# Expert chunks fetched one by one between output chunks, layer 1's squares piece by piece, and the first two column tiles behind a norm side by side

## What was changed

Layer 1's four early expert chunks are issued before the output chunks 2, 4 and 6 and behind the last one, in place of all four before output chunk 1. Layer 1's squares wait for one piece of the residual each, in place of all eight. In three places (`kv0`/`kv1` of both layers, `fa 0`/`fg 0` of the dense channel mixer) the first two column tiles are computed side by side, piece by piece, in the two banks. Where layer 0 begins, the roundings of the first chunks stand at other pieces.

```diff
--- before.py
+++ after.py
@@ -534,10 +534,10 @@
 
             total = len(CHUNK)
             for c in range(total):
-                if c == CHUNK[("out", 1, 1)]:
-
-                    sp.wait_ge(chunk_used, CHUNK[("gate", 1, 7, 2)] + 1)
-                    for i in range(4):
+                for i in range(3):
+                    if c == CHUNK[("out", 1, 2 * i + 2)]:
+
+                        sp.wait_ge(chunk_used, CHUNK[("gate", 1, 7, 2)] + 1)
                         fetch_first(i)
                 if c >= RAW:
 
@@ -552,7 +552,7 @@
                         sp.wait_ge(sc_ready, sum(len(UNITS[i]) for i in range(L + 1)))
                         sp.dma_start(wsT[:], A["wsT"][L]).then_inc(layer_landed, 16)
                         sp.dma_start(bsp[:], A["bsp"][L]).then_inc(layer_landed, 16)
-
+            fetch_first(3)
             sp.wait_ge(chunk_used, total)
             sp.dma_start(iota[:], A["iota"]).then_inc(const_landed, 16)
             sp.dma_start(rc[:], A["rc"]).then_inc(const_landed, 16)
@@ -640,6 +640,18 @@
                     mm = mm3(b[:, 0:ntok], wh[:, cols], wl[:, cols], xh[:, k, 0:ntok], xl[:, k, 0:ntok],
                              k == 0, k == nk - 1)
                 mm.then_inc(signal, 1)
+
+            def column_pair(keys, xh, xl, wait_x):
+
+                ws = [weights(key) for key in keys]
+                bs = [bank(key) for key in keys]
+                for k in range(KD):
+                    pe.wait_ge(x_lo, wait_x[k])
+                    cols = slice(k * P, (k + 1) * P)
+                    for (wh, wl), b in zip(ws, bs):
+                        mm = mm3(b[:], wh[:, cols], wl[:, cols], xh[:, k, :], xl[:, k, :], k == 0, k == KD - 1)
+                        if k == KD - 1:
+                            mm.then_inc(chunk_used, 1)
 
             def stat_bank():
 
@@ -720,9 +732,8 @@
 
                 xw = [xl_seen + k + 1 for k in range(KD)]
                 xl_seen += KD
-                column_tile(("kv0", L), ah, al, KD, TOK, wait_x=xw)
-                for t in ("kv1", "kr"):
-                    column_tile((t, L), ah, al, KD, TOK)
+                column_pair((("kv0", L), ("kv1", L)), ah, al, xw)
+                column_tile(("kr", L), ah, al, KD, TOK)
                 for t in ("q0", "q1", "q2"):
                     column_tile((t, L), ah, al, KD, nq)
                 for i in range(4):
@@ -923,8 +934,11 @@
                     k0 = 0
                     for g, ng in enumerate(FF_GROUPS):
                         for k in range(k0, k0 + ng):
-                            column_tile(("fa", k), ah, al, KD, TOK, wait_x=xw if k == 0 else None)
-                            column_tile(("fg", k), ah, al, KD, TOK)
+                            if k == 0:
+                                column_pair((("fa", 0), ("fg", 0)), ah, al, xw)
+                            else:
+                                column_tile(("fa", k), ah, al, KD, TOK)
+                                column_tile(("fg", k), ah, al, KD, TOK)
                             if k < 2 * KD:
                                 mod_chunk()
                             if k in (KD + 2, 2 * KD + 2):
@@ -1130,9 +1144,11 @@
                         nc.scalar.activation(dst[:, k, lo:hi], t16[:, k, lo:hi], ACT.Identity,
                                              bias=modT[:, s, 24 * which + k:24 * which + k + 1]).then_inc(x_hi, 1)
 
-            def pre_squares():
+            def pre_squares(of_residual):
 
                 for k in range(KD):
+                    if of_residual:
+                        act.wait_ge(res_ready, n.next(res_ready))
                     nc.scalar.activation(t16[:, k, :], hres[:, k, :], ACT.Square).then_inc(sq_ready, 1)
 
             def round_e(it, c):
@@ -1155,16 +1171,15 @@
                 nq = live(L)
                 if L == 0:
                     act.wait_ge(xt_landed, 16)
-                    pre_squares()
+                    pre_squares(False)
                     copy_rows(0)
                     root(TOK, 1.0 / D, 0)
                     copy_rows(1)
                     act.wait_ge(par_landed, 32)
                     round_to(0)
-                    affine_hi(0, TOK, ah, (3, 6))
+                    affine_hi(0, TOK, ah, (1, 6))
                 else:
-                    act.wait_ge(res_ready, n.next(res_ready, KD))
-                    pre_squares()
+                    pre_squares(True)
                     root(TOK, 1.0 / D, 0)
                     copy_rows(2 * VECS - 2)
                     copy_rows(2 * VECS - 1)
@@ -1563,7 +1578,7 @@
                     dve.wait_ge(par_landed, 32)
                     modulation(0, 0, 16)
                     dve.wait_ge(xt_landed, 16)
-                modulated(0, TOK, ah, al, (2, 5, 8) if L == 0 else ())
+                modulated(0, TOK, ah, al, (1, 2, 8) if L == 0 else ())
                 if L:
                     modulation(1, 16, 48)
```

## The program it belongs to

```python
for layer in range(DEPTH):
    ...
    a_lat = modulate(rms_norm(h_lat, g_pre_t), sh_t, sc_t)
    a_ctx = modulate(rms_norm(h_ctx, g_pre_t), csh_t, csc_t)
    y_lat, y_ctx = token_mixer(a_lat, a_ctx, ...)      # w_in, three branches, gates, w_out
    h_lat = h_lat + gt_t * rms_norm(y_lat, g_post_t)
    ...
    f_lat_in = modulate(rms_norm(h_lat, g_pre_f), sh_f, sc_f)
    ...
    if layer % 2 == 0:
        f = swiglu(tokens, ffn_w13[idx], ffn_w2[idx])
    else:
        f = moe_swiglu(tokens, router_w[idx], moe_w13[idx], moe_w2[idx])
    h_lat = h_lat + gt_f * rms_norm(f_lat, g_post_f)
```

## The kernel as it stood

| | before |
|---|---|
| time, median of 3 runs | 2568.89 us (2568.54 to 2573.36) |
| profiled execution: its time / its span | 2565.24 us / 2563.4 us |
| PE busy | 2413.9 us (94%) |
| DVE busy | 1755.0 us (68%) |
| ACT busy | 1385.1 us (54%) |
| chain that ended last, by engine | PE 85%, DVE 9%, ACT 3%, issue 1%, DMA 1% |
| mean granted PE clock | 0.968 of full speed |

### One profiled run, no edit

How to read it: one execution, slowest core, us unless ns; L and a number is a source line. 1 busy time by engine, 2 the same in 40 slices (tenths; PEclk the granted TensorE clock), 3 DMA queues, 4 the chain that set the end, 5 groups by cost and what they waited for, 6 DMA issues and landing times.

```text
span 2563.4 us, 32159 instructions
## 1 busy us (share of the span) xinstructions
PE 2413.9 (94%) x12058; PEld 1946.4 (76%) x12058; DVE 1755.0 (68%) x1806; ACT 1385.1 (54%) x1455; POOL 46.1 (2%) x87
## 2 busy tenths in 40 slices
PE   6989999998999997877988999999999999999997
PEld 3757778875787884756886788888888888888886
DVE  3569753426333334778655989898889888888886
ACT  3366343333222222565545677777777777777775
POOL 0001000001000000000000000000000000000000
PEclk8989999999999998988998999999999999999998
DMA  7245223345434333313462889999999999989894
GB/s 269 76 131 186 66 91 105 109 157 190 139 107 140 99 100 114 99 42 103 148 236 99 335 351 368 351 366 350 367 342 369 356 361 352 364 343 373 339 373 178
DMA packets 104679, 579.36 MB, mean 226 GB/s; under 512 B 11920, under 2 KB 13840, under 8 KB 54800
## 3 DMA queue, kind: packets, MB, share of 16 engines
q1 hardware_dynamic: 93072, 536.21, 56.8%
q0 software_dynamic: 11520, 41.95, 4.7%
HBM read 577.06 MB, written 1.05 MB: 226 GB/s over the span
## 4 chain that ended last, share of the span: by engine, by line
PE 85%; DVE 9%; ACT 3%; issue 1%; DMA 1%; SPq 0%; DVEq 0%; ACTq 0%
PE bank L616 25%; PE bank L618 25%; PE bank L617 25%; DVE cacc L1534 2%; PE bank L679 2%; PE bank L986 1%; PE bank L778 1%; DVE rstd L1475 1%; PE bank L1051 1%; PE bank L798 1%; DVE t L1490 1%; PE bank L654 1%; DVE al L1496 1%; DVE wlo L1455 1%; DMA mod_s<-in_mod 1%
## 5 line engine op out<-in xcount | busy, mean ns | idle before, releaser
L1756 DVE TENSOR_TENSOR elo<-eraw,ehi 128x2048 fp32r<-128x2048 f32 x388 | 884.9, 2287 | 136.3 <-ACT ehi L1143 135.1
L1143 ACT CAST ehi<-eraw 128x2048 fp32r<-128x2048 f32 x388 | 741.3, 1914 | 253.7 <-PE bank L618 249.8
L1455 DVE TENSOR_TENSOR wlo<-raw,whi 128x1024 fp32r<-128x1024 f32 x220 | 269.5, 1225 | 309.8 <-ACT whi L1099 308.0
L616 PE MATMUL bank<-ah,whi 128*128 128x512 f32 (+1 forms) x1088 | 399.9, 368 | 23.9 <-DVE al L1496 15.6
L616 PE MATMUL bank<-ehi,xgh 128*128 128x512 f32 x1024 | 405.8, 396 | 1.5 <-DVE xgl L1762 1.2
L617 PE MATMUL bank<-elo,xgh 128*128 128x512 f32 x1024 | 399.6, 390 | 0.0
L618 PE MATMUL bank<-ehi,xgl 128*128 128x512 f32 x1024 | 399.4, 390 | 0.0
L617 PE MATMUL bank<-al,whi 128*128 128x512 f32 (+1 forms) x1088 | 391.1, 359 | 0.0
L618 PE MATMUL bank<-ah,wlo 128*128 128x512 f32 (+1 forms) x1088 | 390.9, 359 | 0.0
L1099 ACT CAST whi<-raw 128x1024 fp32r<-128x1024 f32 x220 | 229.2, 1042 | 129.4 <-PE bank L618 117.3
L616 PEld LDWEIGHTS bank<-ah,whi 128*128 128x128 f32 x1088 | 208.3, 191 | 70.3 <-DVE al L1496 17.5
(11 more groups left out here) (270 smaller groups left out, 2778.7 us busy)
## 6 DMA issues: line engine op xcount, KB each, us to landing
eraw<-in_moe SPq DMA_DIRECT2D x388, 1024.0 KB, 4.9
raw<-in_dense SPq DMA_DIRECT2D x220, 512.0 KB, 3.5
mod_b<-in_mod POOLq DMA_DIRECT2D x48, 512.0 KB, 5.3
mod_a<-in_mod POOLq DMA_DIRECT2D x32, 512.0 KB, 4.2
mod_s<-in_mod SPq DMA_DIRECT2D x16, 512.0 KB, 12.9
hres<-in_xT SPq DMA_DIRECT2D x1, 2048.0 KB, 8.1
wsT<-in_wsT SPq DMA_DIRECT2D x2, 512.0 KB, 3.6
out_h<-hres SPq DMA_DIRECT2D x2, 512.0 KB, 3.0
```

What stands on the lines that cost most here:

```text
L616: pe.matmul(dst, wh, xh, start=first, stop=False, skip_group_check=True)
L1143: nc.scalar.copy(ehi[c % ESPLIT][:], eraw[c % ERAW][:]).then_inc(e_hi, 1)
L1455: dve.tensor_tensor(wlo[c % SPLIT][:], raw[c % RAW][:], whi[c % SPLIT][:].bitcast(F32), ALU.subtract).then_inc(w_lo, 1)
L1756: dve.tensor_tensor(elo[c % ESPLIT][:], eraw[c % ERAW][:], ehi[c % ESPLIT][:].bitcast(F32), ALU.subtract).then_inc(e_lo, 1)
```

## Timing with the edit

Faster: a run takes 1.4% less time than it did.

The kernel after took 2529.15 us (median of 6 runs, 2527.08 to 2541.16) against 2568.59 us before (median of 6): 39.4 us less, a ratio of 0.9855 with a 95% interval of 0.9833 to 0.9876. The profiled execution of after has a span of 2526.0 us, 37.4 less than the one of before.

What follows compares the result with a forecast made beforehand. PE was taken to bound the whole kernel, so gains came only where PE waits: 12.5 (output stage) + 11 (squares) + 11.5 (pairs) = 35 us, 2569 - 35 = 2534 us, range 2526 to 2545.

Steps and rivals of the forecast that it cites:

- The output stage of layer 1: Layer 1's output stage: output chunk 1 issued ahead of the experts comes early; 11 us plus 1.5 us, together 12.5 us.
- 11 us for the wait: Layer 1's output stage: PE's 11.2 us wait for the last merged piece goes, taken as 11 us.
- 1.5 for matmuls that no longer start at the lower clock: Layer 1's output stage: matmuls no longer start at the lower clock after the idle stretch, 1.5 us more.
- the later expert chunks would just fit between output chunks: Layer 1's output stage: two output chunks with one expert chunk, 2 MB in 6.6 us of PE work, just fit.
- The squares before layer 1: Reciprocal to last square before layer 1: 28.3 us against 16.5 before the dense mixer; 11 of the 11.8 us gained.
- the modulation chunks might take some of it back: Squares before layer 1: later modulation chunks may take a little of the 11.8 us difference, leaving 11.
- The pairs: Three column pairs: 5 us in layer 0, 4 before the dense mixer, 2.5 in layer 1; together 11.5 us.
- the rest (`wlo`) of the third chunk does come late: Layer 1's pair: DVE has modulation work first, so the third chunk's rest comes late; gain 2.5 us.
- The fear that the pairs run at half clock throughout: All three pairs: PE stays at half clock, 8 x 2.6 us, some 4 us lost in each; slower overall 0.02.
- The forecast's time of 2577 us for that course: Whole kernel: half-clock pairs, late output chunks and modulation chunks holding the squares end near 2577 us; slower 0.02.
- the expert stage behind would shift: Expert stage behind layer 1's output: it only shifts, with all 35 us gained on PE's path.

## Looking back

### Why the prediction was right, and which step of it failed

The time forecast was 2534 us (2526 to 2545) and the measured one 2529.15 us; 35 us were to go, 39.4 went by medians and 37.4 between the two profiled executions. The main cause is that PE waited in three kinds of places for work that was ready or could have been, and now waits far less there:

- **The output stage of layer 1: 13.0 us, forecast 12.5.** Output chunk 1 (512 KB of weights) had been issued behind 4 MB of expert weights and took 11.40 us to land; ACT sat in its rounding, so the last piece of the activation that the output tiles multiply came late, and PE waited 11.2 us. Now that wait is 0.7 us. With this edit alone the stage took 33.5 us against 46.5 and the kernel 2557.8 against 2568.3. The forecast had 11 us for the wait and 1.5 for matmuls that no longer start at the lower clock. The wait gave 10.5, and the clock 2.5, which the forecast had too small: behind the long wait the first output tile ran at a granted clock of 0.51 and took 6.03 us, and now it takes 3.50 at 1.00. That the later expert chunks would just fit between output chunks held: the tiles come every 3.30 us. With all four still in one go, one output chunk later, the stage took 40.7 us and PE waited 5.0 us, so issuing the first output chunk ahead of the block gave less than half of the gain. The Trainium skill ("DMA: Bandwidth & Descriptors", section "Queues, rings and completion order") says that each DMA engine takes a queue's descriptors in ring order. The trace agrees: a 512 KB chunk behind the 4 MB took 11.4 us, where the median of all 220 of them is 3.5 us.
- **The squares before layer 1: 12.0 us, forecast 11.** ACT had waited for all eight pieces of the residual before it squared the first. PE's wait for the first square fell from 13.8 to 3.1 us, and the stretch from the residual's reciprocal to the last square from 28.3 to 16.4 us, what the same code already took before the dense mixer. With this edit alone the stage took 20.6 us against 32.5. That the modulation chunks might take some of it back did not happen.
- **The pairs: 12.2 us, forecast 11.5.** With the second tile's matmuls done in the time between two pieces, the stages with them are 5.4 us shorter in layer 0, 3.9 in the dense mixer and 2.9 in layer 1 (forecast 5, 4 and 2.5); with the pairs alone they were 4.5, 3.3 and 2.9 us shorter. In layer 0 the roundings of the first chunks moved with the pair, and their share is not shown. In layer 1 the rest (`wlo`) of the third chunk does come late, behind DVE's modulation work, but PE idles only 0.8 us for it. The fear that the pairs run at half clock throughout did not come true: in layer 0 only the first three of 16 groups did, until 43.06 us. The forecast's time of 2577 us for that course is not the sum of its terms: some 4 us lost in each of three places is the only loss that it gives a size, and that is 12 us and not 8.

These add up to 37.2 us. **The step that failed** is the sum's silence on everything between these places: it had no term for those stages, and said only that the expert stage behind would shift, which held (1187.4 and 1186.8 us). The stages between moved by more than any error of the three terms, both ways, with the same instructions: in the full change layer 0 took 1.5 us more between its keys and the norm behind its output tiles, and layer 1 took 1.6 less between its keys and its last gate tile. That the two nearly cancel in that trace is luck, though all six runs of the full change lie in the forecast range. In five kernels with part of the change left out that last stage took 233.5 to 236.0 us, against 226.4 before, and nearly all of the difference lies in its attention: from the keys' copy to attention's last reciprocal it took 70.7 to 72.1 us there, and 62.9 to 64.5 in the other three. In 40 us of its attention PE had a granted clock of 0.74 and did 163 matmuls with the fetch order alone, against 1.00 and 224 in the full change; over the same 40 us the other four of the five had 0.79 to 0.84. There attention's matmuls are short and stand between waits for ACT and DVE, and PE's granted clock went between its two levels, 1.2 and 2.4 GHz.

This is also why parts measured alone can't be added by their medians. Alone the fetch order took 10.5 us off, the squares 10.5 and the pairs 9.8, which is 30.8 and not 39.4; without the pairs the change was worth 18.6 us, without the fetch order 26.3. Stage by stage they nearly do add: the output stage is 33.5 us in every kernel that has the new order, and the squares 20.5 to 20.6 us in every one that has them piece by piece; the stages with pairs differ by up to 0.9 us between kernels that have them. That each part helped the others is therefore not what these stages show.

The level of the clock is not fixed by the kernel. The full change took 2527.08 us in a run with a mean granted clock of 0.975 and 2541.16 us in one with 0.969, and 35 runs of the kernel before lie between 2561.63 us (0.970) and 2575.97 us (0.964). The Trainium skill ("TensorE: Matmul & The Clock Gate", "Part 1: The HAM clock gate") calls the number of matmuls that one and the same kernel runs at the lower level at its start "run-variable"; no run here counts them there, but in these two kernels the slowest run has the lower mean clock and the fastest the higher. What stays open is in which stage the clock of the other runs differed, since each kernel has one trace, and whether the point of time at which attention is reached plays a part: the five kernels with one or two of the three parts ran much of that stage at the lower level, while the kernel before, the full change and the kernel with the four chunks moved as a block did not.

### What to carry to other kernels

A prefetch for a later stage belongs behind the loads that the present stage rounds next, and in portions that fit between them: behind 4 MB in one go the next needed chunk took 11.2 to 11.9 us to land, and the stage lost 13.0 us when that was output chunk 1 and 7.2 us when it was output chunk 2. When two places have the same structure and one takes 12 us longer, compare what each waits for; the time of the other is the forecast. When parts of a change are measured alone, read their worth from their own stages in a trace, since a median of the whole carries the clock of every other stage.

### What the runs showed of the hardware

One stage of about 226 us took 224.8 to 226.4 us in three traces and 233.5 to 236.0 us in five others, with the same instructions and a DMA share of 0.00 in 40 us of its attention. A group of eight matmuls there took 0.84 us in one and 1.60 us in another. The swing of up to 11 us is nearly as large as each of the three parts of the change.

After 11.2 us without work PE ran the next output tile's matmuls 0.21 us apart for 6 us, and then 0.12 us apart; after a wait of 0.7 us it kept the 0.12 us. So this wait cost 2.5 us more than its own length.
